# Mixing two tiles ahead instead of one, with half of the folded query weights read back for each tile

## The diff under test

Mixing, scores and the first half of the top-k (pieces 0 to 22, 23 to 30 and 31 to 34, table `MIX`) now run two tiles ahead of the dots, and the rest of the top-k (pieces 35 to 49, `TAIL`) one tile ahead, in the same segment; both are spread over its 64 half steps. The top-k's lists move from `arena` into the lower half of `wq`, along with a copy `hx` of the next tile's rows. That half of the folded weights (4 blocks of 1 MB) is stored to DRAM once, and read back into parts of `arena` for every tile from tile 2 on. Tile 2's mixing and tile 3's run beside tile 0's last products and tile 1's dots. At the boundary ScalarE copies the finished sum, the first 14 dots of a tile take their rows from `hx`, and VectorE's statistics, the wait for the seed and the copy of the rows come between dots. `V` gathers signal in pairs on one semaphore.

```diff
-VECTOR_ALL = [6, 7, 9, 10, 11, 13, 14, 16, 17, 19, 20, 22, 23, 25, 26, 27, 29, 30, 31, 32, 33, 35, 36] + [38] * 8 + [
-    43, 44, 46, 47, 48, 49, 50, 51, 52, 53, 54, 55, 56, 57, 58, 59, 60, 61, 62]
-TENSOR_ALL = VECTOR_ALL[0:23] + [37, 38, 38, 39, 39, 40, 40, 41] + VECTOR_ALL[31:49] + [63]
-SCALAR_ALL = VECTOR_ALL
...
+
+EARLY_MIX = phase(range(12), [69, 70, 73, 75, 77, 79, 81, 83, 87, 89, 91, 94])
+LATE_MIX = phase(list(range(12, 23)) + list(range(31, 35)), [1, 3, 4, 5, 7, 8, 9, 10, 12, 14, 15, 21, 22, 23, 24])
+LATE_MIX_PE = tensor_phase(LATE_MIX, **route_phase(17, 2), n35=25)
+NEXT_MIX = phase(list(range(23)) + list(range(31, 35)),
+                 [26, 27, 29, 30, 32, 34, 35, 37, 38, 40, 41, 43, 44, 46, 47, 48, 50, 51, 52, 53, 54, 56, 57, 61, 62, 62, 63])
+NEXT_MIX_PE = tensor_phase(NEXT_MIX, **route_phase(58, 2), n35=63)
+FIRST_TAIL = phase(range(35, 50), [25, 26, 28, 30, 31, 33, 36, 39, 42, 44, 46, 49, 51, 59, 60])
+FIRST_TAIL_PE = {48: 59, 49: 61}
+MIX = phase(list(range(23)) + list(range(31, 35)),
+            [8, 9, 10, 12, 14, 16, 18, 20, 22, 24, 26, 27, 29, 31, 33, 35, 36, 38, 39, 40, 43, 45, 47, 55, 57, 59, 61])
+MIX_PE = tensor_phase(MIX, **route_phase(49, 2), n35=63)
+TAIL = phase(range(35, 50), [1, 3, 8, 9, 11, 13, 17, 19, 23, 27, 31, 35, 37, 50, 53])
+TAIL_PE = {48: 51, 49: 54}
 FOLD_SLOT, FOLDS = 1, 2
+SUM_AT, ROWS_AT = 4, 6
...
+        w_dram = nc.dram_tensor("w_dram", (4, P, KD // 2, 512), fp32).ap()
...
-        rest = view(3072, 2 * PH, NK)
-        top, itop = view(5120, 2 * PH, TOPK), view(5376, 2 * PH, TOPK, dt=u32)
-        ftop = view(5632, PH, 2, TOPK)
-        cand, cid, crest = view(5888, PH, NCAND), view(6288, PH, NCAND), view(6688, PH, NCAND)
-        best, ibest, fbest = view(7088, PH, TOPK), view(7216, PH, TOPK, dt=u32), view(7344, PH, TOPK)
-        fex = view(7472, PH, TOPK)
-        den = view(7600, 2, PH)
-        eq = view(1024, TOPK, NCAND)
+        w_part = [view(1024, KD // 2, 512), view(3072, KD // 2, 512), view(6144, KD // 2, 512)]
+        Lists = namedtuple("Lists", "rest top itop ftop cand cid crest best ibest fbest fex den eq")
+
+        def lists(at, eq_at):
+
+            return Lists(at(0, 2 * PH, NK), at(2048, 2 * PH, TOPK), at(2304, 2 * PH, TOPK, dt=u32), at(2560, PH, 2, TOPK),
+                         at(2816, PH, NCAND), at(3216, PH, NCAND), at(3616, PH, NCAND), at(4016, PH, TOPK),
+                         at(4144, PH, TOPK, dt=u32), at(4272, PH, TOPK), at(4400, PH, TOPK), at(4528, 2, PH),
+                         at(eq_at, TOPK, NCAND))
+
+        lower = wq[:, KD // 2:KD, :].rearrange("p k e -> p (k e)")
+
+        def lower_view(at, *dims, dt=fp32):
+            return shaped(lower[:, at:at + int(np.prod(dims))], dims, dt)
+
+        lists_of = [lists(lambda at, *dims, dt=fp32: view(3072 + at, *dims, dt=dt), 1024 - 3072), lists(lower_view, 4544)]
+        hx = lower[:, 5376:5376 + D]
+
+        def lists_for(t):
+
+            return lists_of[0 if isinstance(t, int) and t == 0 else 1]
+
+        def streamed(t):
+
+            return not (isinstance(t, int) and t < 2)
...
                     for k in range(KD - 2):
+                        if k == 4 and streamed(t):
+                            sp.wait_ge(w_stored, 64)
+                            sp.wait_ge(w_free, 1)
+                            sp.sem_inc(w_free, -1)
+                            sp.dma_start(w_part[0], w_dram[0]).then_inc(w_in[0], 16)
                         sp.wait_ge(b_wo_free1 if k % 2 else b_wo_free0, 1)
...
                     sp.dma_start(wo[0], wo_v[KD - 2]).then_inc(b_wo0, 16)
+                    if streamed(t):
+                        sp.wait_ge(w_free, 1)
+                        sp.sem_inc(w_free, -1)
+                        sp.dma_start(w_part[1], w_dram[1]).then_inc(w_in[1], 16)
+                        sp.dma_start(w_part[2], w_dram[2]).then_inc(w_in[2], 16)
+                        sp.wait_ge(w_read_a, 1)
+                        sp.sem_inc(w_read_a, -1)
+                        sp.dma_start(w_part[0], w_dram[3]).then_inc(w_in[0], 16)
 
                 def store(t):
...
                     more_loads(t)
-                with sp.Fori(0, T - 3) as t:
-                    loads(t + 3)
+                with sp.Fori(0, T - 4) as t:
+                    loads(t + 4)
                     store(t)
                     sp.sem_inc(b_pr_free, 1)
-                    more_loads(t + 3)
-                for t in range(T - 3, T - 1):
+                    more_loads(t + 4)
+                for t in range(T - 4, T - 1):
                     store(t)
                     sp.sem_inc(t_free, 1)
...
 
-                def route(i):
+                def route(i, from_dram):
 
                     half, group = i % 2, i // 2
                     o = banks[1 + group // 2][:, 512 * (group % 2):512 * (group % 2) + 512]
+                    if from_dram and half:
+                        pe.wait_ge(w_in[group % 3], 16)
+                        pe.sem_inc(w_in[group % 3], -16)
                     for k in range(4 * half, 4 * half + 4):
-                        last = nc.tensor.matmul(o, h1T[:, k, :], wq[:, k, 512 * group:512 * group + 512],
-                                                start=k == 0, stop=k == KD - 1)
-                    if i == 3:
-                        last.then_inc(b_scores_a, 1)
+                        w = w_part[group % 3][:, k - 4, :] if from_dram and half else wq[:, k, 512 * group:512 * group + 512]
+                        last = nc.tensor.matmul(o, h1T[:, k, :], w, start=k == 0, stop=k == KD - 1)
+                    if i == 1 and from_dram:
+                        last.then_inc(w_read_a, 1)
+                    elif i == 3:
+                        last.then_inc(b_scores, 1)
                     elif i == 7:
                         last.then_inc(b_scores, 1)
 
...
+                def turn_gates():
+
+                    pe.wait_ge(g_w, 1)
+                    pe.sem_inc(g_w, -1)
+                    nc.tensor.transpose(b0[:, 0:P], gl[:, :], ident).then_inc(g_wT, 1)
+
                 def seed():
 
+                    turn_gates()
                     pe.wait_ge(g_accfree, 1)
                     pe.sem_inc(g_accfree, -1)
                     for n in range(2):
                         last = nc.tensor.matmul(acc_ps[:, 512 * n:512 * n + 512], const("ident_a"), h1c[:, 512 * n:512 * n + 512],
                                                 start=True, stop=False, skip_group_check=True)
                     last.then_inc(g_seed, 1)
-                    pe.wait_ge(g_w, 1)
-                    pe.sem_inc(g_w, -1)
-                    nc.tensor.transpose(b0[:, 0:P], gl[:, :], ident).then_inc(g_wT, 1)
...
-                def segment(t, ahead, behind):
+                def segment(t, ahead):
 
                     seed()
-                    if behind:
-                        norm_rows(2, t_ln)
                     for s in range(USEG):
-                        if s == 3 and behind:
+                        if s == 4:
                             boundary_rows()
-                        if ahead:
-                            at(TENSOR_ALL, 2 * s, t + 1)
-                            at(TENSOR_ALL, 2 * s + 1, t + 1)
+                        for half in (2 * s, 2 * s + 1):
+                            if ahead > 0:
+                                at(TAIL_PE, half, t + 1)
+                            if ahead > 1:
+                                at(MIX_PE, half, t + 2)
                         weighted(t - 1, s)
+                        if s == 0:
+                            norm_rows(2, t_ln)
...
-                        pe.sem_inc(s_folded, 1)
+                        pe.sem_inc(s_folded, 2)
                 seed()
                 for s in range(VSEG):
                     weighted(0, s, True)
-                    at(TENSOR_AT, 2 * (USEG + s), 1)
-                    at(TENSOR_AT, 2 * (USEG + s) + 1, 1)
+                    for half in (2 * (USEG + s), 2 * (USEG + s) + 1):
+                        at(TENSOR_AT, half, 1)
+                        at(EARLY_MIX, half, 2)
                 for s in range(USEG):
-                    at(TENSOR_ALL, 2 * s, 2)
-                    at(TENSOR_ALL, 2 * s + 1, 2)
+                    for half in (2 * s, 2 * s + 1):
+                        at(LATE_MIX_PE, half, 2)
+                        at(FIRST_TAIL_PE, half, 2)
+                        at(NEXT_MIX_PE, half, 3)
                     if s % 2:
                         weighted(0, NSTEP // 2 + s // 2)
...
+                def keep(group):
+
+                    act.dma_start(w_dram[group], wq[:, KD // 2:KD, 512 * group:512 * group + 512]).then_inc(w_stored, 16)
+
+                def rows_ahead():
+                    nc.scalar.copy(hx, h1n[:, :]).then_inc(b_hx, 1)
+                    act.wait_ge(b_hx, 1)
+                    act.sem_inc(b_h1n_free, 1)
...
+                    if u > 0 and u % 8 == 0:
+                        keep(u // 8 - 1)
...
-                def weights():
```

(248 more changed lines are left out.)

43 lines of the change are left out of this document (24 added, 19 removed).

## What the kernel has to compute

```python
h = layer_norm(x, ln_in_g, ln_in_b)
mix = mixing_sublayer(h, w_in, conv_w, a_sinks, ..., w_out)       # window attention | gated delta rule, then w_out
h = layer_norm(DN_ALPHA * h + mix, ln1_g, ln1_b)
# peer_sublayer
q = einsum('bsd,de->bse', h, w_query)                             # 8 heads x 2 halves x 128
scores = einsum('bshpd,hpnd->bshpn', q, sub_keys)
s_top, i_top = top_k(scores, 16)
cand = s_top[..., 0, :, None] + s_top[..., 1, None, :]            # 16 x 16 pairs
best, ci = top_k(cand, 16)
expert = i1 * 128 + i2                                            # from i_top at ci
gates = softmax(best)
act = gelu(einsum('tkd,td->tk', expert_u[expert], h)) * gates
ffn = einsum('tk,tkd->td', act, expert_v[expert])
h = layer_norm(DN_ALPHA * h + ffn, ln2_g, ln2_b)
```

## Where the time went without the edit

| | before |
|---|---|
| time, median of 3 | 3580.34 us (3575.16 to 3580.81) |
| the profiled execution | 3574.01 us, span 3572.2 us |
| busy: PE, VectorE, ScalarE, GpSimd | 2127.5, 2129.1, 372.6, 2177.8 us |
| granted TensorE clock, mean | 0.745 of full speed |
| DMA | 1184.40 MB, mean 332 GB/s |
| packets of the gathers (software queue) | 1073.87 MB, 79.0% of 16 engines' span |

### Its profile

The page is one execution under the profiler, slowest core; times in us unless marked ns, Lnnn a source line. Parts: engine busy times, 40 slices in busy tenths (PEclk is TensorE's granted clock), DMA queues, the critical chain, the costliest instruction groups (busy, mean ns, idle before and its releaser), DMA issues. The chain is left out here.

```text
span 3572.2 us, 32899 instructions
## 1 busy us (share of the span) xinstructions
PE 2127.5 (60%) x9905; PEld 1068.6 (30%) x9905; DVE 2129.1 (60%) x4918; ACT 372.6 (10%) x688; POOL 2177.8 (61%) x2079
## 2 busy tenths in 40 slices
PE   6899968554662666347634765466635673433365
PEld 4665746312421332024201421143203320100011
DVE  4342377784778655956586657765686559544400
ACT  3231133101100100010001100010001000000000
POOL 1000035676675776777677776777676767777775
PEclk9999989786875678668765777578756785555677
DMA  8524147999897999999999999999999999999998
GB/s 288 148 66 123 49 162 265 349 373 359 329 376 270 350 398 378 367 357 370 391 365 348 365 403 367 348 349 403 370 371 342 390 384 371 377 409 408 390 404 328
DMA packets 399087, 1184.40 MB, mean 332 GB/s; under 512 B 54625, under 2 KB 122546, under 8 KB 397874
## 3 DMA queue, kind: packets, MB, share of 16 engines
q0 software_dynamic: 294912, 1073.87, 79.0%
q1 hardware_dynamic: 39106, 69.39, 5.4%
q10 hardware_dynamic: 64880, 38.84, 3.8%
HBM read 1162.00 MB, written 19.96 MB: 331 GB/s over the span
## 5 line engine op out<-in xcount | busy, mean ns | idle before, releaser
L1944 DVE CUSTOM_DVE_ANT_0 U<-U,h1c 128x1024 f32<-128x1024 f32 x1024 | 1230.2, 1227 | 684.0 <-DMA U<-in_expert_u,eidx 620.5
L879 POOL DMA_INDIRECT U<-in_expert_u,eidx x1024 | 1078.1, 1053 | 430.3 <-issue 277.4
L1256 PE MATMUL bank<-V,Zb 128*32 128x512 f32 x3712 | 702.8, 898 | 890.4 <-DMA V<-in_expert_v,eidxT 883.5
L887 POOL DMA_INDIRECT V<-in_expert_v,eidxT x832 | 895.3, 1076 | 377.6 <-issue 215.2
L1256 PEld LDWEIGHTS bank<-V,Zb 128*32 128x32 f32 x3712 | 139.9, 143 | 1355.1 <-issue 1354.1
L261 PE MATMUL bank<-V,U 128*128 128x387 f32 (+2 forms) x1056 | 314.2, 457 | 10.5 <-PEq L259 10.4
L909 POOL COPY eidx<-eidx_n 128x128 uint32<-128x128 uint32 x8 | 3.8, 478 | 447.9 <-POOLq L908 447.9
L261 PEld LDWEIGHTS bank<-V,U 128*128 128x128 f32 x1056 | 200.2, 192 | 114.8 <-issue 18.0
L1062 PE MATMUL bank<-wq,arena 128*128 128x512 f32 x448 | 213.4, 636 | 8.9 <-PEq L1188 8.9
L1019 PE MATMUL bank<-arena 128*128 128x512 f32 x224 | 121.6, 688 | 33.7 <-PEq L1025 20.0
L323 DVE SCALAR_TENSOR_TENSOR U<-bank,U 128x384 f32<-128x384 f32 (+3 forms) x108 | 61.8, 572 | 118.3 <-DVEq L318 107.7
(11 more groups left out here) (266 smaller groups left out, 2522.5 us busy)
## 6 DMA issues: line engine op xcount, KB each, us to landing
arena<-in_w_out SPq DMA_DIRECT2D x56, 512.0 KB, 7.5
U<-in_w_in ACTq DMA_DIRECT2D x36, 512.0 KB, 3.9
U<-in_expert_u,eidx POOLq DMA_INDIRECT x1024, 6.6
V<-in_expert_v,eidxT POOLq DMA_INDIRECT x928, 6.7
raw<-proj_dram SPq DMA_DIRECT2D x8, 1344.0 KB, 35.7
wq<-in_w_query SPq DMA_DIRECT2D x4, 2048.0 KB, 14.8
proj_dram<-U ACTq DMA_DIRECT2D x42, 192.0 KB, 1.9
xin<-in_x SPq DMA_DIRECT2D x8, 512.0 KB, 5.3
```

Source lines behind the costliest of these rows:

```text
L879: pool.indirect_dma_start(U[:, c % NU, :], None, expert_u[0], rows(ap=eidx[:, e, c:c + 1], axis=0)).then_inc(g_u[c % NU], 16)
L887: pool.indirect_dma_start(V[:, c % NV, :], None, expert_v[0], rows(ap=eidxT[:, e, token:token + 1], axis=0)).then_inc(g_v[c % NV], 16)
L1256: last = nc.tensor.matmul(acc_ps[NSTEP * j:NSTEP * j + NSTEP, 512 * n:512 * n + 512], Zb[:, i // 4 % 2, i % 4, j, NSTEP - 1 - i:2 * NSTEP ...
L1944: ins = nc.vector.tensor_tensor_reduce(out=U[:, c % NU, :], in0=U[:, c % NU, :], in1=h1c[:, :], scale=1.0, scalar=0.0, op0=ALU.mult, op1=A ...
```

## A guess before measuring

The prediction took the stream of gathers as the bound, slowed mostly by buffers that VectorE or TensorE free late. Terms of -60, -32 and +50 us summed to -42 us, so about 3538 us, range 3465 to 3615 us.

## Measured

The kernel now needs 1.2% more time.

| | before | after |
|---|---|---|
| time, median | 3578.81 us (3569.02 to 3587.17) | 3619.45 us (3611.61 to 3631.35) |
| the profiled execution | 3574.01 us, span 3572.2 us | 3626.46 us, span 3624.7 us |
| DMA | 1184.40 MB | 1213.67 MB |

The kernel is slower: the ratio is 1.012, with a 95% interval of 1.010 to 1.014. The median before is of eight executions taken beside those of the kernel after, and the profiled execution of the kernel after lies 7 us above its median, so intervals of the profiles add up to somewhat more than the 41 us between the medians.

What follows compares the result with a forecast made beforehand.

Steps and rivals of the forecast that it cites:

- The gain of 15 us in each of four tiles: Steady tiles: 361 us at 400 GB/s with 4.2 MB more, against 379; 15 us less taken in each of four, -60 us.
- The tile before the last: Mixing ends one tile earlier, so this tile loses its mixing and should run near 347 us: -32 us.
- the moved mixing: At the start, beside another tile's top-k: half of VectorE's 96 us a tile above its dots, with waits, +50 us.
- That the change would let the gathers run faster: Steady tiles: thinner top-k and less VectorE work at the boundary would raise the gathers from 370 to 400 GB/s.
- That the reads would run in the room so gained: Steady tiles: 4.2 MB of query weights added to 140 MB would still take 361 us at 400 GB/s, against 379.
- counter-case: DMA engines already full: reads cost 11 us in each of four tiles, start 50, 32 back, 3642 us; chance of slower 0.26.

## Afterwards

### Why the prediction was wrong

The forecast was 3538 us, faster by 42; the kernel took 3619.45 us against 3578.81, slower by 41, and 4 us above the upper end of the range. Two costs make it slower, and each was measured by taking it away. The reads of query weights cost 36 us: with 64 KB a read instead of 1 MB the kernel took 3583.03 us. The mixing of one tile, moved to where the gathers of tiles 0 and 1 run, cost 50 us: without it and its loads the kernel took 3569.91 us. Without both it took 3528.89 us, 91 us less, so the costs add. All that the change gives back, in the steady tiles and in the tile before the last, is 50 us and doesn't make up for the two.

The forecast was a sum of three terms. The gain of 15 us in each of four tiles (2 to 5), -60 us, is the one that failed: the intervals of these tiles, each from the first gather of its `expert_u` rows to that of the next tile, changed by +19, -3, -5 and -9 us, +2 us together. The tile before the last, taken at -32 us, came to -22 us, and the moved mixing, taken at +50 us, cost 50 us.

- **That the change would let the gathers run faster** was right. The forecast read from the rate of a steady tile that VectorE's dense top-k and the tile's boundary held the buffers, and the rate of a steady tile rose from 370 GB/s to between 385 and 388 GB/s. With the reads cut, a steady tile took 366 to 367 us against 381 to 383 us before, 15 to 17 us less; the forecast had 15 us, but with the reads in them. That these two holders were the cause of the slower rate is not shown by a run.
- **That the reads would run in the room so gained**, so that 15 us a tile were left, is the step that failed. The forecast divided the tile's bytes, with the reads, by 400 GB/s. The steady tile ran at 385 GB/s with 144.67 MB and at 384 GB/s with 140.71 MB: the rate was no higher with more to carry, so 4 MB cost 10 us a tile. In tiles 3 to 5, 3, 5 and 9 us were left. The forecast had this price, 11 us a tile, but only in its counter-case, where nothing would be gained; both were true at once. It also put the reads in four tiles, but six tiles have them: those of tiles 2 and 3 both run in tile 1's interval, where the DMA engines were less full (share 0.91) and 8 MB cost only 7 us.
- **That tile 6 without mixing would run near the last tile's 347 us** was a little too much: it took 354 us against 376, a gain of 22 us where 32 were forecast, and 347 to 356 us in the five other kernels that have the change. It still carries the second half of a top-k; whether that is the rest wasn't tried.
- **The moved mixing at +50 us** was of the right size, 50 us by the run without it, and partly by luck. The forecast set it from VectorE's time, half of the 96 us a tile above its dots, with waits. The mixing kept VectorE busy for 40 us (1934 us with it, 1894 us without, over the eight intervals), but what was paid is mostly GpSimd's standing still behind TensorE. The intervals of the first three tiles grew by 45, 22 and 19 us, 86 in all, because the reads of tiles 2 and 3 lie in the second of them and those of tile 4 in the third (7 and 9 us less with the reads cut). About 8 us of the third, tile 2's, are left with reads and mixing both taken away (386 us against 378 before), which stay open; VectorE is busy there for 266 us, against 252 to 255 us in tiles 3 to 5.
- **How the mixing costs** is seen in the stretch where tile 0's rows of `expert_v` are gathered into both `V` and `U` buffers. TensorE's part of a mixing piece waits for VectorE's steps of the mixing and, where these stand behind another tile's top-k, for that too, and the products behind it in TensorE's program order don't run meanwhile. The longest such wait was 18.4 us, about 11 us of it the mixing's own steps, and GpSimd waited 46 us for buffers in a stretch that had under 2 us of such waits before and 2 to 3 us with the mixing left out. It is mainly the work of the engines, not its loads: with the loads kept and the work left out the kernel took 3574.56 us, 5 us more than without either. Nor is it the placing alone: with the first twelve pieces of this mixing moved behind tile 0's last product, tile 0's interval gave back 41 us, the next one took 72 us more, and the kernel took 3642.87 us.

Not separated: which part of the 15 us comes from spreading the top-k, which from the new boundary and which from `V` gathers signalling in pairs. And the 50 us that the kernel gains without both costs isn't a kernel to be had, since it leaves out work that every tile needs.

### What to carry to other kernels

Where a stream of transfers sets the pace, add the price of every added byte at the rate that the stream reaches before counting gains, even if another queue issues it, and take the rate from the same mix of work, not from the best stretch: here 3.96 MB more a steady tile cost 10 us at 385 GB/s, where the forecast had counted on 400. Where the stream has gaps, the price can be lower (here 7 us for 8 MB), so price each stretch by itself. Software pipelining one stage deeper doesn't remove a stage's work, it moves one copy of it into the fill, the stretch before the steady loop, where the loop's slack may not exist: cost the fill as its own term (here 50 us). When a chain between engines runs beside a stream, look for the buffer that is held while one engine waits for another in program order; moving the chain to another place in the order may not help, as here, where it made the kernel 23 us slower still.

### What the hardware showed that I had not expected

The DMA share said little about room near its top. It was 0.97 in a steady tile at 370 GB/s and 0.99 to 1.00 at 385 to 388 GB/s, and taking 4 MB away left it at 0.99 and the rate at 384 GB/s. A gather of `expert_u` in a steady tile took 6.4 us from issue to landing before (first line, median in the last column) and 9.4 us after (second line), and 9.2 us with the reads cut.

```profile
U<-in_expert_u,eidx POOLq DMA_INDIRECT x128, 6.4
```
```profile
U<-in_expert_u,eidx POOLq DMA_INDIRECT x128, 9.4
```

The rate rose by 4% and the time to landing by 47%. From these, as an estimate, about half as many gathers again were in flight at once, and most of that went into waiting in line rather than into rate.
